# The output-coefficient tables of a state-space mixer: moved from VectorE ahead of pass 1 to GpSimd behind it

## The chip, the cores and the metric

The kernel runs as one program on all 8 cores of a Trainium2 chip. Each core takes half of one prompt sequence and 16 of 128 decode sequences; nothing is exchanged between cores. The time is that of the slowest core, in microseconds. Engines: TensorE (PE), VectorE (DVE), ScalarE (ACT), GpSimd (POOL) and SyncE (SP), which issues transfers.

## The reference

One layer of a decoder: an input projection, then a pooling mixer on half of the channels and a state-space (S5) mixer on the other half, an output projection with a layer norm, cross-attention with a layer norm, and a gated MLP with a layer norm. What matters here is the state-space mixer:

```python
lam_bar = jnp.exp(lam * dt)
b_bar = ((lam_bar - 1.0) / lam)[:, :, None] * lax.complex(b_re, b_im)
c = lax.complex(c_re, c_im)
bu = jnp.einsum('gnc,btgc->btgn', b_bar, uf)
bu = bu.at[:, 0].add(lam_bar[None] * h0)
_, h = lax.associative_scan(_ssm_combine, (a, bu), axis=1)
y = jnp.real(jnp.einsum('gcn,btgn->btgc', c, h)) + d_skip * uf
z = jax.nn.gelu(y)
out = z * jax.nn.sigmoid(z @ w_glu + b_glu)
```

There are 64 groups of 16 channels and 64 complex states. The recurrence over 2048 time steps is h[t] = lam_bar * h[t-1] + bu[t].

## The kernel before

The kernel runs its phases in series: input projection and pooling (`phase1`, `phase2`), the tables of the state-space mixer (`phase3_tables`), the mixer (`phase3_main`), its gate (`phase3_glu`), output projection, attention, MLP.

Time is cut into 128 chunks of 16 steps. `phase3_tables` computes `PWre`, `PWim`, the powers -15 to 16 of lam_bar for 32 pairs of groups on 128 partitions (a pair of groups x 64 states). From them it builds two kinds of tables in bf16. `Xre`/`Xim` are powers times the input coefficients (`BBre`, `BBim`): 4 triples of two products and one addition or subtraction, each of 2048 elements per partition, on GpSimd, by way of the buffers T2 and T3. `Yre`/`Yim` (called YimN in the trace) are powers times the output coefficients `cre`, `cim` and `ncim` = -cim: 8 triples of 2176 elements, on VectorE, by way of T0 and T1. Behind the X products GpSimd also copies 12 small vectors of powers into `COEF` and `L16`.

`phase3_main` has three stages. **Pass 1** goes over the 64 groups: GpSimd builds a tile D4 (called D in the trace) for every pair of groups from COEF, TensorE multiplies it with X into BCT, transposes the input UU into UT, and multiplies the two into the chunk sums `SP`, which ScalarE and VectorE empty from PSUM by turns. X is read in pass 1, Y is not. The **recurrence** over the 128 chunks follows on VectorE: three instructions a step (TW, TT, CUR, the last adding a column of SP), two buffers CUR by turns, and a copy of the new state back into SP on GpSimd (key SPo). After it ScalarE converts SP into the bf16 tile `SBF`, while VectorE takes the decode states `H0t` through two complex products (`cmul`). **Pass 2** goes over the 64 groups again: TensorE multiplies X with Y, GpSimd copies Y into the tile CCP, TensorE multiplies UT and SBF, and ScalarE applies the gelu.

The order on each engine is the order in which the Python code emits operations for it. Waits come from keys: an operation names what it reads (`r`) and writes (`w`), and `FW` derives a semaphore wait from each. Where memory is used again under another name, `fw.retire(old, new)` makes the new key wait for all users of the old. So SP (at the address of T0 to T3) waits for the users of T0 to T3:

```python
fw.retire(["T0", "T1", "T2", "T3"], ["SP"])
fw.op("pool", "memset", w=["SP"], ap=SP[:, :, :, 0], constant=0.0)
```

All computing helpers (`tt`, `ts`, `fw.op`) record their instructions on line 86, and `copy` on lines 190 (ScalarE) and 192 (others), so tiles, not lines, tell operations apart.

Of the kernel before, what the change touches and what calls it, by code (L numbers as in the profile page):

```python
# [18 lines left out]
CH = 16  # L19
# [187 lines left out]
OFF_BT = 70656 + 35328  # L207
OFF_WS = 141312
# [242 lines left out]
class KernSSM:  # L451
# [10 lines left out]
    def phase3_tables(self):  # L462
        fw = self.fw
# [23 lines left out]
        PWre = self.PWre = self.misc("PWre", [128, 32, 33], F32)  # L487
        PWim = self.PWim = self.misc("PWim", [128, 32, 33], F32)
# [8 lines left out]
        Yre = self.Yre = self.sb("Yre", [128, 32, 17, CH], BF16, OFF_AT)  # L497
        Yim = self.Yim = self.sb("YimN", [128, 32, 17, CH], BF16, OFF_AT + 17408)
# [5 lines left out]
        e = "dve"  # L504
        S = lambda n: ["sm_" + n]
# [31 lines left out]
        self.tt(e, sm["kre"], sm["kre"], sm["den"], ALU.mult, S("kre") + S("den"), S("kre"))
        self.tt(e, sm["kim"], p1im, sm["lre"], ALU.mult, PW + S("lre"), S("kim"))
        self.tt(e, sm["dt"], sm["nre"], sm["lim"], ALU.mult, S("nre") + S("lim") + S("kre"), S("dt"))
# [4 lines left out]
        t2 = T[1][:, 0:512].rearrange("p (g c) -> p g c", c=CH)  # L544
        self.tt(e, t1, bc_c(sm["kre"]), sm["bre"], ALU.mult, S("kre") + S("bre") + PW, ["T0"])
        self.tt(e, t2, bc_c(sm["kim"]), sm["bim"], ALU.mult, S("kim") + S("bim") + PW, ["T1"])
        self.tt(e, sm["BBre"], t1, t2, ALU.subtract, ["T0", "T1"], S("BBre"))
# [4 lines left out]
        for h in range(2):  # L552
            gs = slice(16 * h, 16 * h + 16)
            v1 = T[2][:, 0:2048].rearrange("p (g s c) -> p g s c", s=8, c=CH)
            v2 = T[3][:, 0:2048].rearrange("p (g s c) -> p g s c", s=8, c=CH)
# [3 lines left out]
            bbim = sm["BBim"][:, gs, :].unsqueeze(2).to_broadcast([128, 16, 8, CH])  # L559
            rr = PW + S("BBre") + S("BBim")  # L560
            for (o_, x1, y1, x2, y2, op) in ((Xre, npre, bbre, npim, bbim, ALU.subtract),
# [1 line left out]
                self.tt("pool", v1, x1, y1, ALU.mult, rr + ["X"], ["T2"])  # L563
                self.tt("pool", v2, x2, y2, ALU.mult, rr + ["X"], ["T3"])
                self.tt("pool", o_[:, gs], v1, v2, op, ["T2", "T3"], ["X"])
        for h in range(4):
            gs = slice(8 * h, 8 * h + 8)
            v1 = T[0][:, 0:2176].rearrange("p (g s c) -> p g s c", s=17, c=CH)
            v2 = T[1][:, 0:2176].rearrange("p (g s c) -> p g s c", s=17, c=CH)
            ppre = PWre[:, gs, 16:33].unsqueeze(3).to_broadcast([128, 8, 17, CH])  # L570
            ppim = PWim[:, gs, 16:33].unsqueeze(3).to_broadcast([128, 8, 17, CH])
            bc_s = lambda v: v[:, gs, :].unsqueeze(2).to_broadcast([128, 8, 17, CH])
            rr = PW + S("cre") + S("cim") + S("ncim")
            for (o_, x1, y1, x2, y2) in ((Yre, ppre, bc_s(sm["cre"]), ppim, bc_s(sm["cim"])),
                                         (Yim, ppre, bc_s(sm["ncim"]), ppim, bc_s(sm["cre"]))):
                self.tt(e, v1, x1, y1, ALU.mult, rr + ["YT"], ["T0"])
                self.tt(e, v2, x2, y2, ALU.mult, rr + ["YT"], ["T1"])
                self.tt(e, o_[:, gs], v1, v2, ALU.subtract, ["T0", "T1"], ["YT"])
        for t, mi in ((0, 16 + 15), (1, 16 + 7)):
            cv = COEF[:, :, 4 * t:4 * t + 4]  # L580
            self.copy("pool", cv[:, :, 0], PWre[:, :, mi], PW, ["COEF"])
# [7 lines left out]
        self.dbg("PWre", PWre, PW)  # L589
        self.dbg("PWim", PWim, PW)  # L590
        self.dbg("Xre", Xre, ["X"], BF16)
        self.dbg("Yre", Yre, ["YT"], BF16)
        self.dbg("YimN", Yim, ["YT"], BF16)
        self.dbg("BBre", sm["BBre"], S("BBre"))


# [24 lines left out]
class KernSSM2:  # L621
    def phase3_main(self, stop=None):
        fw = self.fw
        UU, UUs = self.UU, self.UUs
        Xre, Xim, Yre, Yim = self.Xre, self.Xim, self.Yre, self.Yim
# [21 lines left out]
        SP = self.sb("SP", [128, 2, 32, K1 + 1], F32, OFF_SP)  # L647
# [64 lines left out]
        if stop == "pass1":  # L712
            self.dbg("SP", SP, ["SP"])
            return
        e = "dve"
        fw.op(e, "memset", r=["WSR"], w=["CUR0"], ap=CUR[0], constant=0.0)
        fw.op(e, "memset", r=["WSR"], w=["CUR1"], ap=CUR[1], constant=0.0)
# [4 lines left out]
        for k in range(128):  # L722
            c0, c1 = CUR[k % 2], CUR[(k + 1) % 2]
            k0, k1 = "CUR%d" % (k % 2), "CUR%d" % ((k + 1) % 2)
            win = _b.AP(tensor=c0.tensor, offset=c0.offset, ap=[list(c0.ap[0]), [32, 2], [32, 2], [1, 32]])
            self.tt(e, TW, L4, win, ALU.mult, ["L16", k0], ["TT0"])
            self.tt(e, TT[2][:, 0:2, :], TW[:, 0, :, :], TW[:, 1, :, :], ALU.add, ["TT0"], ["TT2"])
            self.tt(e, c1.rearrange("p (r c) g -> p r c g", r=2),
                    TT[2][:, 0:2, :].unsqueeze(1).to_broadcast([128, 2, 2, 32]),
                    SP[:, :, :, k + 1].unsqueeze(1).to_broadcast([128, 2, 2, 32]), ALU.add, ["TT2", "SP"], [k1])  # L730
            self.copy("pool", SP[:, :, :, k + 1], c1[:, 0:2, :], [k1], ["SPo"])
        fw.dma("sp", None, "p_ssm", r=["CUR0"], out=p_ssm, in_=CUR[0][:, 0:2, :])
        H0 = self.sb("H0", [128, 2, 32, 16], F32, OFF_SP - 0 + 0) if False else None
        h0t = self.sb("H0t", [128, 2, 32, 16], F32, OFF_BT + 17664)
        tq = [self.sb("TQ%d" % i, [128, 32, 16], F32, OFF_BT + 17664 + 4096 + 2048 * i) for i in range(3)]
        allsm = ["sm_" + n for n in ("bre", "bim", "cre", "cim", "BBre", "BBim", "ncim", "lre", "lim", "lstep",
                                     "dt", "a", "th", "den", "nre", "kre", "kim")]
        fw.retire(allsm, ["H0t", "TQ"])
        fw.dma("sp", None, "ld_h0", w=["H0t"], out=h0t, in_=h0_d)
        PWre, PWim = self.PWre, self.PWim  # L740
# [3 lines left out]
        PW = ["PWre", "PWim"]  # L744

        def cmul(out_re, out_im, are, aim, bre_, bim_, rk, wk):
            self.tt(e, tq[0], are, bre_, ALU.mult, rk + ["TQ"], ["TQ"])
            self.tt(e, tq[1], aim, bim_, ALU.mult, rk + ["TQ"], ["TQ"])
            self.tt(e, tq[2], are, bim_, ALU.mult, rk + ["TQ"], ["TQ"])
            self.tt(e, out_re, tq[0], tq[1], ALU.subtract, ["TQ"], wk)  # L750
            self.tt(e, tq[0], aim, bre_, ALU.mult, rk + ["TQ"], ["TQ"])
            self.tt(e, out_im, tq[2], tq[0], ALU.add, ["TQ"], wk)

        cmul(SPS[:, 0], SPS[:, 1], n12re, n12im, h0t[:, 0], h0t[:, 1], PW + ["H0t", "WSR"], ["SPS"])
        cmul(h0t[:, 0], h0t[:, 1], l16re, l16im, SPS[:, 0], SPS[:, 1], PW + ["SPS"], ["H0t"])
        self.tt(e, h0t, h0t, SP[:, :, :, 129:K1 + 1], ALU.add, ["H0t", "SP"], ["H0t"])
        fw.dma("sp", None, "s_ssm", r=["H0t"], out=s_ssm, in_=h0t)
        self.copy("act", SBF[:, :, :, 0:128], SP[:, :, :, 0:128], ["SP", "SPo", "WSR"], ["SBF"])
        self.copy("act", SBF[:, :, :, 128:K1], SPS, ["SPS"], ["SBF"])
        self.dbg("SP", SP, ["SP", "SPo"])  # L760
# [4 lines left out]
        for i in range(2):  # L765
            d = {}
# [85 lines left out]
class KernRest:  # L852
# [67 lines left out]
    def phase3_glu(self):  # L920
        fw = self.fw
# [38 lines left out]
        self.sg_off = [self.a2_off(1024) for i in range(2)]  # L960
        SG = [self.sb("SG%d" % i, [128, 512], BF16, self.sg_off[i]) for i in range(2)]
        ABT = self.ABT
        fw.retire(["H0t", "TQ"], ["ABT%d" % m for m in range(8, 16)])
        sgi = [0]

        def epi(mo, banks):
# [510 lines left out]
```

How the kernel before makes its waits and increments, by code:

```python
                def body(e, mine=mine, ename=ename):  # L128
                    waited = {}
                    for o in mine:
                        need = {}
                        for d in o.deps:
                            sem, val = ops[d].sig
                            key = id(sem)
                            if waited.get(key, 0) >= val:
                                continue
                            if key not in need or need[key][1] < val:
                                need[key] = (sem, val)
                        for key, (sem, val) in need.items():
                            e.wait_ge(sem, val)
                            waited[key] = val
                        ins = o.fn(e)
                        if o.sig is not None:
                            ins.then_inc(o.sig[0], 16 if o.is_dma else 1)
                    if ename == final_wait_eng:
                        for k in dma_keys:
                            e.wait_ge(dsem[k], dcnt[k])
```

## Time and profile before

| | us |
|---|---|
| timed runs | 3112.88 and 3289.03, median 3200.95 |
| profiled execution | 3104.42, its span on the slowest core 3102.8 |
| spans of the eight cores | 3054.4 to 3102.8 |
| TensorE busy (core 0) | 2137.8, 69% |
| VectorE busy | 1199.5, 39% |
| ScalarE busy | 652.1, 21% |
| GpSimd busy | 486.2, 16% |

The profile shows one execution on its slowest core, core 0. Times in its rows are microseconds from the start of the span. A row of the timeline has start, duration, engine, line, operation, output<-inputs, shapes, and in brackets how long the engine was idle before it and what ended that. The duration of a GpSimd or VectorE instruction includes time for which it stood still after its start.

### The profile page before, as it was taken

How to read it: one execution, taken by the hardware profiler on the slowest of the kernel's cores; microseconds unless marked ns; L12 is line 12 of the kernel's file. 1: busy time of each engine (PE TensorE's matmuls, PEld its weight loads, DVE VectorE, ACT ScalarE, POOL GpSimd, SP SyncE). 2: the span in 40 equal slices, each digit the busy share in tenths (PEclk: the TensorE clock that was granted, in tenths of full speed). 3: DMA queues.
4: the chain of work that ended last, by engine and by line, in shares of the span. 5: the costliest groups of instructions: out<-in, count | busy, mean ns of one | idle time of the engine just before them, and what ended most of it. 6: DMA issues, size and time to landing. Idle time of an engine off the chain costs nothing.

```text
span 3102.8 us, 42436 instructions; the slowest of 8 cores (3054.4 to 3102.8 us)
## 1 busy us (share of the span) xinstructions
PE 2137.8 (69%) x14584; PEld 1145.9 (37%) x14584; DVE 1199.5 (39%) x2691; ACT 652.1 (21%) x1371; POOL 486.2 (16%) x623
## 2 busy tenths in 40 slices
PE   1994202910696970679654793499999999999980
PEld 1872101600243430444422341244444444444440
DVE  0122287367562235000433226433433334333457
ACT  0110110300352022111422112233213031230122
POOL 0001257333340102100011002100000000000012
PEclk9997655555587985889855697799999999999995
DMA  9218500000006402964179820345344444444322
GB/s 157 38 5 40 34 0 0 1 1 1 15 2 173 82 1 41 187 126 77 20 126 169 155 42 0 62 63 83 59 80 70 69 67 65 76 63 72 59 39 117
DMA packets 178161, 196.49 MB, mean 63 GB/s; under 512 B 130208, under 2 KB 135200, under 8 KB 176928
## 3 DMA queue, kind: packets, MB, share of 16 engines
q0 software_dynamic: 44608, 165.54, 31.8%
q1 hardware_dynamic: 133344, 28.25, 6.8%
q8 instruction: 121, 1.98, 0.3%
q14 instruction: 88, 0.72, 0.1%
HBM read 343.69 MB, written 15.61 MB: 116 GB/s over the span
## 4 chain that ended last, share of the span: by engine, by line
PE 55%; DVE 18%; DMA 15%; issue 5%; ACT 3%; another core or an unknown queue 2%; DVEq 1%; POOL 1%; ACTq 0%; POOLq 0%; SPq 0%
PE psb L86 48%; DVE LNT L86 5%; PE psb L278 4%; DMA ws<-kTs 3%; DMA Es<-poolT 3%; DVE T L86 3%; DMA GS<-convT 2%; PE psbf L86 2%; DVE CUR L86 2%; DMA p_mem_v<-STG 1%; DVE TW L86 1%; DMA ws<-w_k 1%; DVE SM L86 1%; DMA ws<-w_out 1%
## 5 line engine op out<-in xcount | busy, mean ns | idle before, releaser
L86 PE MATMUL psb<-AT,ws 128*128 128x512 bf16 (+1 forms) x5760 | 910.1, 321 | 99.9 <-DMA ws<-w_gate 83.8
L86 PEld LDWEIGHTS psb<-AT,ws 128*128 128x128 bf16 x5760 | 445.7, 98 | 563.2 <-issue 115.9
L86 PE MATMUL psb<-ACTG,ws 128*128 128x512 bf16 (+1 forms) x2112 | 334.8, 320 | 13.3 <-DVE RT L86 9.1
L86 PEld LDWEIGHTS psb<-ACTG,ws 128*128 128x128 bf16 x2112 | 163.5, 98 | 183.7 <-issue 21.4
L86 DVE SCALAR_TENSOR_TENSOR CA<-GE,CW,CA 128x975 f32<-128x975 f32 (+3 forms) x176 | 133.7, 760 | 135.3 <-ACT CA L86 121.5
L86 DVE TENSOR_TENSOR RT<-RT,psb 128x512 f32<-128x512 f32 (+1 forms) x240 | 128.6, 537 | 131.1 <-PE psb L86 110.8
L86 PE MATMUL psbf<-CST,UU 128*128 128x128 bf16 x256 | 46.3, 278 | 176.4 <-DVE P2UT L192 174.1
L86 DVE SCALAR_TENSOR_TENSOR RT<-RT,psb 128x512 f32<-128x512 f32 x144 | 77.3, 537 | 232.6 <-PE psb L86 220.8
L278 PE MATMUL psb<-ws,XA 128*128 128x256 bf16 x1024 | 114.6, 276 | 64.6 <-DMA ws<-w_in_s 64.6
L278 PEld LDWEIGHTS psb<-ws,XA 128*128 128x128 bf16 x1024 | 100.9, 99 | 77.9 <-issue 65.3
L86 PE MATMUL psb<-ABT,ws 128*128 128x512 bf16 (+1 forms) x768 | 122.2, 323 | 8.6 <-DMA ws<-w_out 8.6
L86 PE MATMUL psb<-D,Xre 64*128 64x128 bf16 x128 | 31.8, 297 | 131.6 <-POOL D L86 131.6
L86 ACT ACTIVATE BTt<-RT 128x1104 bf16<-128x1104 f32 x48 | 50.6, 1112 | 326.0 <-PE psb L86 219.9
L192 DVE CAST UE<-psb 128x512 bf16<-128x512 f32 x88 | 41.1, 467 | 195.9 <-ACT PCV L190 190.2
L190 ACT ACTIVATE GE<-psb 128x512 f32<-128x512 f32 x88 | 56.0, 636 | 275.7 <-PE psb L86 270.8
L86 PE MATMUL psb<-MT,ws 128*128 128x256 bf16 x256 | 36.2, 311 | 107.7 <-DMA ws<-w_k 107.7
L86 DVE TENSOR_REDUCE SM<-psb 4x1 f32<-4x256 f32 (+2 forms) x100 | 41.0, 410 | 179.0 <-PE psb L86 178.7
L86 PE MATMUL psb<-ws,BTt 128*4 128x256 bf16 x256 | 64.4, 405 | 55.5 <-DMA ws<-kTs 55.5
L86 PEld LDWEIGHTS psbf<-CST,UU 128*128 128x128 bf16 x256 | 16.6, 107 | 208.9 <-issue 208.9
L86 POOL TENSOR_SCALAR AT<-LNT,GB 128x1104 bf16<-128x1104 f32 x48 | 60.7, 1266 | 205.9 <-DVE LNT L86 205.9
L239 POOL DMA_DIRECT2D ws<-w_down x48 | 25.7, 537 | 409.0 <-PE psb L86 409.0
L86 ACT ACTIVATE RT<-LNT,GB 128x1104 f32<-128x1104 f32 x48 | 62.8, 1307 | 122.2 <-DVE LNT L86 122.2
(216 smaller groups left out, 2805.2 us busy)
## 6 DMA issues: line engine op xcount, KB each, us to landing
ws<-w_gate POOLq DMA_DIRECT2D x22, 1024.0 KB, 9.0
ws<-w_up POOLq DMA_DIRECT2D x22, 1024.0 KB, 9.5
ws<-w_down POOLq DMA_DIRECT2D x40, 512.0 KB, 5.8
ws<-kTs POOLq DMA_DIRECT2D x16, 1024.0 KB, 16.0
ws<-vs POOLq DMA_DIRECT2D x16, 1024.0 KB, 13.9
RT<-xr SPq DMA_DIRECT2D x4, 2208.0 KB, 33.2
yT<-RT SPq DMA_DIRECT2D x4, 2208.0 KB, 6.6
XA<-xa POOLq DMA_DIRECT2D x4, 2048.0 KB, 35.6
```

The costliest lines, as they stand in the source:

```text
L86: fn = lambda e, name=name, kw=kw: getattr(e, name)(**kw)
L190: self.fw.op("act", lambda e: e.activation(out=out, in_=in_, func=AF.Copy), r=r, w=w)
L192: self.fw.op(eng, lambda e: e.tensor_copy(out=out, in_=in_), r=r, w=w)
L239: self.fw.dma("pool", lambda e: e.dma_start(out=dst, in_=src, max_dma_last_dim=8192), key, w=[key])
L278: fw.op("pe", lambda e, ps=ps, kc=kc, s=s, W=W: e.matmul(ps[:, 0:256], XA[:, kc, s, :], W[:, kc, :], start=(kc == 0), stop=(kc == KC - 1)) ...
```

## The change

The 8 triples for Yre and Yim are taken out of `phase3_tables` and put, on GpSimd, into `phase3_main` between pass 1 and the recurrence. They use two new buffers YV0 and YV1 in memory that SBF takes later, and SBF waits for their last use. The copy of the state into SP in each step of the recurrence goes from GpSimd to ScalarE. As the output coefficients (`cre`, `cim`, `ncim`) are now needed longer, `H0t` and the buffers TQ lie on the memory of `bre`, `bim`, `BBre` and `BBim` alone, TQ has two buffers instead of three, and `cmul` has its six instructions in another order.

```diff
--- before.py
+++ after.py
@@ phase3_tables
+        self.sm = sm
...
-        for h in range(4):
-            gs = slice(8 * h, 8 * h + 8)
-            v1 = T[0][:, 0:2176].rearrange("p (g s c) -> p g s c", s=17, c=CH)
-            v2 = T[1][:, 0:2176].rearrange("p (g s c) -> p g s c", s=17, c=CH)
-            ppre = PWre[:, gs, 16:33].unsqueeze(3).to_broadcast([128, 8, 17, CH])
-            ppim = PWim[:, gs, 16:33].unsqueeze(3).to_broadcast([128, 8, 17, CH])
-            bc_s = lambda v: v[:, gs, :].unsqueeze(2).to_broadcast([128, 8, 17, CH])
-            rr = PW + S("cre") + S("cim") + S("ncim")
-            for (o_, x1, y1, x2, y2) in ((Yre, ppre, bc_s(sm["cre"]), ppim, bc_s(sm["cim"])),
-                                         (Yim, ppre, bc_s(sm["ncim"]), ppim, bc_s(sm["cre"]))):
-                self.tt(e, v1, x1, y1, ALU.mult, rr + ["YT"], ["T0"])
-                self.tt(e, v2, x2, y2, ALU.mult, rr + ["YT"], ["T1"])
-                self.tt(e, o_[:, gs], v1, v2, ALU.subtract, ["T0", "T1"], ["YT"])
@@ phase3_main, behind pass 1
+        YV = [self.sb("YV%d" % i, [128, 8, 17, CH], F32, OFF_WS + 8704 * i) for i in range(2)]
+        smk = lambda n: ["sm_" + n]
+        for h in range(4):
+            gs = slice(8 * h, 8 * h + 8)
+            ppre = self.PWre[:, gs, 16:33].unsqueeze(3).to_broadcast([128, 8, 17, CH])
+            ppim = self.PWim[:, gs, 16:33].unsqueeze(3).to_broadcast([128, 8, 17, CH])
+            bc_s = lambda v: v[:, gs, :].unsqueeze(2).to_broadcast([128, 8, 17, CH])
+            rr = ["PWre", "PWim"] + smk("cre") + smk("cim") + smk("ncim")
+            for (o_, y1, y2) in ((Yre, self.sm["cre"], self.sm["cim"]), (Yim, self.sm["ncim"], self.sm["cre"])):
+                self.tt("pool", YV[0], ppre, bc_s(y1), ALU.mult, rr + ["WSR"], ["YV0"])
+                self.tt("pool", YV[1], ppim, bc_s(y2), ALU.mult, rr + ["WSR"], ["YV1"])
+                self.tt("pool", o_[:, gs], YV[0], YV[1], ALU.subtract, ["YV0", "YV1"], ["YT"])
@@ phase3_main, in each step of the recurrence
-            self.copy("pool", SP[:, :, :, k + 1], c1[:, 0:2, :], [k1], ["SPo"])
+            self.copy("act", SP[:, :, :, k + 1], c1[:, 0:2, :], [k1], ["SPo"])
@@ phase3_main, behind the recurrence
-        tq = [self.sb("TQ%d" % i, [128, 32, 16], F32, OFF_BT + 17664 + 4096 + 2048 * i) for i in range(3)]
+        tq = [self.sb("TQ%d" % i, [128, 32, 16], F32, OFF_BT + 17664 + 8192 + 2048 * i) for i in range(2)]
...
-            self.tt(e, tq[2], are, bim_, ALU.mult, rk + ["TQ"], ["TQ"])
             self.tt(e, out_re, tq[0], tq[1], ALU.subtract, ["TQ"], wk)
-            self.tt(e, tq[0], aim, bre_, ALU.mult, rk + ["TQ"], ["TQ"])
-            self.tt(e, out_im, tq[2], tq[0], ALU.add, ["TQ"], wk)
+            self.tt(e, tq[0], are, bim_, ALU.mult, rk + ["TQ"], ["TQ"])
+            self.tt(e, tq[1], aim, bre_, ALU.mult, rk + ["TQ"], ["TQ"])
+            self.tt(e, out_im, tq[0], tq[1], ALU.add, ["TQ"], wk)
...
+        fw.retire(["YV0", "YV1"], ["SBF"])
```

On VectorE, at the end of the tables, this stood before (T_64 and T_65 are the buffers T0 and T1, the sm_ tiles the coefficients):

```order
L86 TENSOR_SCALAR sm_ncim<-sm_cim 128x512
L86 TENSOR_TENSOR T_64<-PWre,sm_cre 128x2176
L86 TENSOR_TENSOR T_65<-PWim,sm_cim 128x2176
L86 TENSOR_TENSOR Yre<-T_64,T_65 128x2176
L86 TENSOR_TENSOR T_64<-PWre,sm_ncim 128x2176
L86 TENSOR_TENSOR T_65<-PWim,sm_cre 128x2176
L86 TENSOR_TENSOR YimN<-T_64,T_65 128x2176
```

In the changed kernel this stands there; the copies are those of the first groups of pass 1:

```order
L86 TENSOR_SCALAR sm_ncim<-sm_cim 128x512
L192 COPY UT_101<-psbf 128x2x128
L192 CAST BCT_105<-psb 128x256
L192 COPY UT_106<-psbf 64x16
L192 COPY UT_101<-psbf 128x2x128
L192 COPY SP<-psb 128x2x144
```

All 24 product instructions have left VectorE. On GpSimd, at the end of pass 1, the last tiles D were followed by the copies of the recurrence:

```order
L86 TENSOR_TENSOR D_102<-COEF,CST 128x512
L86 TENSOR_TENSOR D_107<-COEF,CST 128x512
L192 COPY SP<-CUR_109 128x64
L192 COPY SP<-CUR_108 128x64
L192 COPY SP<-CUR_109 128x64
```

In the changed kernel they are followed by the first of the 24 product instructions (YV_114 and YV_115 are YV0 and YV1):

```order
L86 TENSOR_TENSOR D_102<-COEF,CST 128x512
L86 TENSOR_TENSOR D_107<-COEF,CST 128x512
L86 TENSOR_TENSOR YV_114<-PWre,sm_cre 128x2176
L86 TENSOR_TENSOR YV_115<-PWim,sm_cim 128x2176
L86 TENSOR_TENSOR Yre<-YV_114,YV_115 128x2176
L86 TENSOR_TENSOR YV_114<-PWre,sm_ncim 128x2176
L86 TENSOR_TENSOR YV_115<-PWim,sm_cre 128x2176
```

The 128 copies now stand on ScalarE, behind its last copies of pass 1.

## Rows read from the trace of the kernel before

**Rows 1.** The page, first part: busy time, share of the span, instructions.

```profile
PE 2137.8 (69%) x14584; PEld 1145.9 (37%) x14584; DVE 1199.5 (39%) x2691; ACT 652.1 (21%) x1371; POOL 486.2 (16%) x623
```

**Rows 2.** Windows: stretch, length, busy (count) of PE, PEld, DVE, ACT, POOL, clock, DMA.

```profile
392.00:521.20 129.20, 0.00 (x0) 0.00 (x0) 119.58 (x58) 6.10 (x8) 98.45 (x27) 0.51 0.00 0
521.20:628.00 106.80, 105.03 (x708) 65.32 (x708) 35.97 (x114) 36.66 (x112) 33.33 (x33) 0.50 0.01 1
628.00:786.40 158.40, 0.76 (x4) 0.25 (x3) 115.23 (x385) 0.02 (x1) 53.32 (x128) 0.50 0.00 1
803.00:985.00 182.00, 164.81 (x1134) 79.08 (x1134) 80.07 (x272) 77.43 (x213) 53.44 (x137) 0.74 0.16 41
```

**Rows 3.** The chain of waits, from 410 to 530 us: start, us, what.

```profile
518.54 2.44 DVE YimN L86
521.20 1.05 POOL D L86
```

**Rows 4.** Timeline of GpSimd, from the X products to the first D.

```profile
418.33 5.83 POOL L86 TENSOR_TENSOR T<-PWre,sm_BBre 128x2048 f32<-128x2048 f32 x1 [51.83 <-DVE sm_ncim L86]
...
491.40 2.44 POOL L192 COPY COEF<-PWre 128x32 f32<-128x32 f32 x1
...
521.08 0.21 POOL L86 MEMSET SP<- 128x64 f32 x1 [2.00 <-DVE YimN L86]
```

**Rows 5.** Timeline of VectorE: Y products beside GpSimd's, and later ones.

```profile
450.65 6.53 DVE L86 TENSOR_TENSOR T<-PWre,sm_cre 128x2176 f32<-128x2176 f32 x1
...
468.93 6.53 DVE L86 TENSOR_TENSOR T<-PWre,sm_ncim 128x2176 f32<-128x2176 f32 x1
...
498.75 2.43 DVE L86 TENSOR_TENSOR T<-PWre,sm_ncim 128x2176 f32<-128x2176 f32 x1
...
506.18 2.43 DVE L86 TENSOR_TENSOR T<-PWre,sm_cre 128x2176 f32<-128x2176 f32 x1
```

**Rows 6.** Timeline in phase 1: a small VectorE copy beside GpSimd, and alone.

```profile
308.72 1.93 POOL L348 TENSOR_TENSOR E<-E 128x990 f32<-128x990 f32 x1 [26.78 <-DVE E L192]
308.81 1.87 DVE L192 COPY PPS<-E 128x15 f32<-128x15 f32 x1
...
329.39 0.17 DVE L192 COPY PPS<-E 128x15 f32<-128x15 f32 x1
```

**Rows 7.** Timeline of one step of the recurrence.

```profile
640.29 0.29 DVE L86 TENSOR_TENSOR TW<-L,CUR 128x128 f32<-128x128 f32 x1
640.31 0.42 POOL L192 COPY SP<-CUR 128x64 f32<-128x64 f32 x1 [0.79 <-DVE CUR L86]
...
641.01 0.38 DVE L86 TENSOR_TENSOR CUR<-TT,SP 128x128 f32<-128x128 f32 x1
641.50 0.29 DVE L86 TENSOR_TENSOR TW<-L,CUR 128x128 f32<-128x128 f32 x1
```

**Rows 8.** Timeline: a D product with a PSUM copy, the last D, the first step.

```profile
527.82 1.04 POOL L86 TENSOR_TENSOR D<-COEF,CST 128x512 bf16<-128x512 f32 x1 [2.48 <-PE psb L86]
...
528.32 0.29 DVE L192 COPY UT<-psbf 128x256 bf16<-128x256 bf16 x1 [0.55 <-PE psbf L86]
...
618.97 1.04 POOL L86 TENSOR_TENSOR D<-COEF,CST 128x512 bf16<-128x512 f32 x1 [2.21 <-PE psb L86]
...
628.09 0.29 DVE L86 TENSOR_TENSOR TW<-L,CUR 128x128 f32<-128x128 f32 x1
```

**Rows 9.** Groups of GpSimd instructions by shape: count, busy us, mean ns, idle before.

```profile
L86 POOL TENSOR_TENSOR D<-COEF,CST 128x512 bf16<-128x512 f32 x32 | 33.3, 1043 | 65.5 <-PE psb L86 65.5
...
L351 POOL TENSOR_TENSOR E<-E 128x520 f32<-128x520 f32 x1 | 1.3, 1286 | 0.1
...
L351 POOL TENSOR_TENSOR E<-E 128x65 f32<-128x65 f32 x2 | 0.6, 302 | 0.3
```

**Rows 10.** Windows of 803 to 900 us, core 1.

```profile
803.00:900.00 97.00, 94.36 (x696) 46.61 (x695) 62.58 (x214) 53.16 (x161) 42.30 (x107) 0.92 0.01 4
```

**Rows 11.** Windows of 803 to 900 us, core 2.

```profile
803.00:900.00 97.00, 93.20 (x447) 38.45 (x448) 41.18 (x145) 34.56 (x104) 30.60 (x75) 0.50 0.02 6
```

More of the change, by code:

```diff
@@ L591, in phase3_tables @@
         self.dbg("Xre", Xre, ["X"], BF16)
-        self.dbg("Yre", Yre, ["YT"], BF16)
-        self.dbg("YimN", Yim, ["YT"], BF16)
         self.dbg("BBre", sm["BBre"], S("BBre"))
@@ L734, in phase3_main @@
         h0t = self.sb("H0t", [128, 2, 32, 16], F32, OFF_BT + 17664)
-        tq = [self.sb("TQ%d" % i, [128, 32, 16], F32, OFF_BT + 17664 + 4096 + 2048 * i) for i in range(3)]
-        allsm = ["sm_" + n for n in ("bre", "bim", "cre", "cim", "BBre", "BBim", "ncim", "lre", "lim", "lstep",
-                                     "dt", "a", "th", "den", "nre", "kre", "kim")]
+        tq = [self.sb("TQ%d" % i, [128, 32, 16], F32, OFF_BT + 17664 + 8192 + 2048 * i) for i in range(2)]
+        allsm = ["sm_" + n for n in ("bre", "bim", "BBre", "BBim")]
         fw.retire(allsm, ["H0t", "TQ"])
@@ L962, in phase3_glu @@
         ABT = self.ABT
-        fw.retire(["H0t", "TQ"], ["ABT%d" % m for m in range(8, 16)])
+        fw.retire(["H0t", "TQ"] + ["sm_" + n for n in self.sm], ["ABT%d" % m for m in range(8, 16)])
         sgi = [0]
```

## The prediction

> **What bounds the kernel now.** I read the counts by engine first: TensorE is busy 69% of the 3102.8 us span and no engine is full [rows 1], so the shares decide nothing and the question is which stage waits for what. The table by stage answers it for the stretch that the change touches [rows 2]. From 392 to 521.2 us TensorE does nothing: VectorE is busy 119.6 of 129.2 us with the tables and GpSimd 98.5. From 521.2 to 628 us runs pass 1, led by TensorE. From 628 to 786.4 us the 128-step recurrence runs on VectorE alone, 385 instructions, and TensorE stands still again. So in this stretch VectorE, then TensorE, then VectorE carry the path, and all other stages follow in series. The chain of waits says the same: it runs through VectorE's products to the last one at 518.54, and only then to GpSimd's first D tile at 521.20 [rows 3]. The tile SP of pass 1 lies on the memory of T0..T3, so GpSimd's memset of SP at 521.08 waits for the last YimN product, and every D tile stands behind it in GpSimd's order [rows 4].
>
> The reader should see one more thing in the rows of the two engines. GpSimd's 12 products for X (2048 elements) take 5.8 us and more each [rows 4], and VectorE's products for Y (2176 elements) take 6.5 us while GpSimd works but 2.43 us once it has finished [rows 5]. VectorE's triple (two products and a subtraction) repeats after 468.93 - 450.65 = 18.28 us beside GpSimd, and after 506.18 - 498.75 = 7.43 us later. The difference, 10.85 us, is one GpSimd triple. They do not overlap at all: they take turns. A tiny instruction fares no better: VectorE's copy into PPS (15 elements) takes 0.17 us alone and 1.87 us when GpSimd's 1.93 us addition started 0.09 us before it [rows 6]. I take from this that an SBUF operation of VectorE and one of GpSimd exclude each other for the whole instruction.
>
> **The change, part by part.**
>
> (1) Y leaves VectorE; its 24 instructions no longer stand before pass 1. What is late next is GpSimd: its X products, 12 small copies, the memsets, then the first D. X alone: a triple costs 10.85 us of turns by the difference above. A D product, whose operands also repeat elements, takes 1.04 us for 512 elements [rows 9]; GpSimd's plain additions give 0.30 us for 65 and 1.29 us for 520 elements [rows 9], so about 0.16 us fixed and 2.16 ns per element. With 0.16 fixed, D runs at 1.72 ns per element, so an X product is 0.16 + 2048 x 1.72 = 3.7 us; a subtraction at the plain rate is 4.6 us; the triple is 12.0 us. Between 10.85 and 12.0 I take 11.5: four triples, 46 us, so X ends at 418.3 + 46 = 464.3 (now 491.4 [rows 4]). The 12 copies took 27 us beside VectorE (491.4 to 518.5) and at 0.3 us each, like the 65-element addition, take 3.6. Memsets and handover: 0.9 us. First D at 468.8 instead of 521.2: **gain 52 us**. Bounds: 10.85 per triple gives 55 us; all three instructions at the plain rate (4.6 us each, 14.1 with gaps) and copies of 0.42 us give 41 us.
>
> (2) Pass 1 itself (107 us) keeps its instructions; its D tiles had no VectorE rival on SBUF before or after. Nothing.
>
> (3) Y enters GpSimd's queue behind the last D tile. That D starts at 618.97 and ends at 620.0; the recurrence starts at 628.09 [rows 8]. In these 8.1 us VectorE only empties PSUM, and such a copy (528.32, 0.29 us) ran at its usual 0.29 us inside a D product of GpSimd (527.82 to 528.86) [rows 8]; so 8 us of Y are hidden. The rest meets the recurrence. A step of it is three VectorE instructions of 128 or 64 elements, each reading SBUF twice, 1.21 us in all (640.29 to 641.50) [rows 7]. If they take turns as in [rows 5, 6], each GpSimd instruction lets about one VectorE instruction pass. The recurrence then advances some 22 instructions, seven steps, while GpSimd finishes, and is late by GpSimd's time. A Y triple is 2176/2048 of an X triple: 10.85 becomes 11.5, 12.0 becomes 12.7; I take 11.8. Eight triples are 94 us, less 8 hidden: **loss 86 us**. Bounds: 84 us at 11.5; at the plain rate 3 x (0.16 + 2176 x 2.16 ns) = 14.6 per triple, 117 - 8 = 109 us. Should the rule of turns fail, the loss is nothing (a rival below).
>
> The Trainium skill prices this otherwise: its page "GPSIMD Engine Reference", section on elementwise cycle accounting, gives 4497 ns for an addition of 2048 fp32 elements, where the pair of turns leaves 10.85/3 = 3.6 us here. By that figure, as an estimate, Y would cost 24 x 4.8 - 8 = 107 us and X alone 54 us, and the change some 63 us in all. I keep the rows for the products, since their operands repeat.
>
> (4) The 128 copies of the state into SP move to ScalarE. Beside GpSimd's copy (0.42 us) the step is 1.21 us [rows 7], and VectorE's instructions are 115.23 / 385 = 0.30 us on average with 0.1 us from one to the next, which accounts for all of it [rows 2]; the copy costs VectorE nothing now. ScalarE is idle there (0.02 us busy in 158.4 [rows 2]), and its result is read only when the state is converted after the last step. Had the copies stayed behind Y on GpSimd, CUR would not have come free; moved, they cost 0. If a ScalarE copy took over a step, 1.2 us, it would be on the path; other ScalarE copies of 256 to 512 elements are far below that in the same stretch (77.43 us for 213 in the later stage, 0.36 each [rows 2]). Bound 0 to 5 us.
>
> (5) cmul with two buffers has the same six instructions, chained by one key as before. SBF now also waits for Y; Y ends near 576 + 86 + 22 x 0.3 = 669 us, the recurrence far later. The first Y matmuls of pass 2, which now run before the recurrence, wait too, with nothing but pass 2 behind them. All hidden, 0; they would cost only if Y ended after the recurrence.
>
> Sum: -52 + 86 = +34, and 1 us for (4) and (5): +35. The recurrence starts at about 576 instead of 628 and ends at 821 instead of 786. Against the profiled execution's 3104.4 us (its span is 3102.8, 1.6 us around it) that is **3140 us**. The two timed runs are 3112.9 and 3289.0, median 3201; the profiled one is 0.3% under the lower. My forecast is for an execution like those two of 3104 to 3113 us.
>
> **Rivals.**
> A, the forecast: turns, with GpSimd's own time for Y laid onto the recurrence. The turns of [rows 5, 6] speak for it, with long and with tiny instructions. With its bounds from +29 (84 - 55) to +53 (94 - 41): 3133 to 3157.
> B, all of GpSimd's products run at the plain rate: 109 - 41 = +68, 3172 us, slower. Place: the 24 Y instructions; it decides once they average over (62 + 41 + 8) / 24 = 4.6 us. For it: the plain additions of [rows 9]; against it: D and the turns of 10.85 us, where three plain ones would be 13.8.
> C, overlap works, because small instructions slip between: -52 us, 3052. For it: the copies of [rows 7] do not stretch VectorE's step. Against it: [rows 6], and that a GpSimd instruction of 3.8 us leaves no gap.
> D, TensorE's clock in pass 2. From 803 to 900 us core 1 had 0.92 granted and 696 matmuls, core 2 had 0.50 (the lower level, 1.2 GHz) and 447 [rows 10, 11]. Pass 2 has 64 x 13 = 832; at 0.217 against 0.139 us each the two differ by 65 us at most. TensorE now stands idle some 245 instead of 174 us before it. If that makes the slowest core rise later by half of this, +30 comes on top: 3170 us. Against it: the idle time of 158 us at 0.50 [rows 2] already leaves the clock at its lower level, so more idleness can't lower it. Luck of the other sign gives -15.
> E, the change does not do what it says (D still waits for VectorE): the order of instructions excludes it; no VectorE product stands ahead of pass 1.
>
> **How the numbers follow.** Chances: A 0.66, B 0.10, C 0.09, D 0.12 and 0.03 for the rest. Likeliest 3140. The range must hold A, most of B and D, with 10 us for the scatter of the clock: 3100 to 3178; C is left out. About 2%, or 62 us, is what a measurement of this kernel tells from no change: from 3104 that is slower above 3166, reached by B, by D and by A's upper edge with bad clock: 0.22. Faster by 2% needs C with a lucky clock: 0.04. Within 2%: 0.74.
>
> **What the profile of after would show.** The first D near 469 us; X products of 3.6 to 4.6 us; 24 GpSimd instructions of about 4 us from 568 to 669 us, with only about one VectorE instruction each between them, of recorded lengths near 4 us; then steps of 1.21 us; the conversion of SP near 821 us. I am wrong if steps of 1.2 us run beside the Y products (then C), if Y takes over 113 us (B), or if the stretch to the conversion is late by 35 us but the total is not (D).

## The result and the profile after

| | before | after |
|---|---|---|
| timed runs, median | 3113.75 us (10) | 3152.63 us (11) |
| ratio after/before | | 1.0111, 95% interval 1.0074 to 1.0149 |
| profiled execution: spans of the eight cores | 3054.4 to 3102.8 us | 3114.0 to 3132.7 us |
| last coefficient (sm_ncim) to the first D tile | 103.5 us | 54.1 us |
| first D tile to the conversion of SP into SBF | 265.3 us | 350.3 us |

The change made the kernel 1.1% slower, about 35 us. The ratios here and below leave out executions in which one die ran at a lower clock, which the medians contain. In the later sets of runs, on two chips, the kernel before had medians of 3100.9 to 3117.0 us, so each kernel is compared with the kernel before of its own set, by ratio. The two stretches in the table are the measure of what follows: they end where the prediction's steps end, and each is the same on all eight cores of a profile within 0.7 us, while the spans of these cores differ by 19 to 48 us. The first got 49.4 us shorter, the second 85.0 us longer, +35.6 us in sum.

The table by stage of the changed kernel, on its slowest core, core 2 (stretch, length, busy and count of PE, PEld, DVE, ACT, POOL, granted clock, DMA share, GB/s), has pass 1, then the time in which GpSimd makes Y, then the rest of the recurrence; [rows 2] is its counterpart:

```profile
476.90:584.20 107.30, 104.66 (x704) 65.25 (x704) 36.09 (x115) 36.68 (x112) 41.28 (x36) 0.50 0.00 1
584.20:678.30 94.10, 0.00 (x0) 0.00 (x0) 91.49 (x23) 2.21 (x7) 92.03 (x22) 0.50 0.00 0
678.30:827.50 149.20, 1.59 (x7) 0.52 (x7) 108.65 (x363) 38.13 (x122) 0.00 (x0) 0.50 0.00 0
```

In the middle stretch VectorE counts as busy for 91.49 of 94.1 us, but it runs 23 instructions there, where 363 fit into the 149 us after it. Busy is not working: the timeline of GpSimd and VectorE shows the two in turns.

```profile
596.71 4.77 POOL L86 TENSOR_TENSOR YimN<-YV,YV 128x2176 bf16<-128x2176 f32 x1
601.62 3.89 POOL L86 TENSOR_TENSOR YV<-PWre,sm_cre 128x2176 f32<-128x2176 f32 x1
605.47 3.89 POOL L86 TENSOR_TENSOR YV<-PWim,sm_cim 128x2176 f32<-128x2176 f32 x1
609.51 4.77 POOL L86 TENSOR_TENSOR Yre<-YV,YV 128x2176 bf16<-128x2176 f32 x1
```

```profile
596.91 4.71 DVE L86 TENSOR_TENSOR TW<-L,CUR 128x128 f32<-128x128 f32 x1
601.73 3.87 DVE L86 TENSOR_TENSOR TT<-TW 128x64 f32<-128x64 f32 x1
605.70 3.90 DVE L86 TENSOR_TENSOR CUR<-TT,SP 128x128 f32<-128x128 f32 x1
...
678.49 0.23 DVE L86 TENSOR_TENSOR TT<-TW 128x64 f32<-128x64 f32 x1
678.82 0.38 DVE L86 TENSOR_TENSOR CUR<-TT,SP 128x128 f32<-128x128 f32 x1
```

Each VectorE instruction starts 0.1 to 0.25 us behind a GpSimd instruction (601.73 and 601.62) and ends 0.1 us behind its end (601.73 + 3.87 = 605.60, and 601.62 + 3.89 = 605.51). The same TT takes 3.87 us there and 0.23 us at 678.49, after the last product; with the copies alone moved it takes 0.22 (640.51, below). One step of the recurrence (596.91 to the next TW at 609.71) takes 12.8 us instead of 1.21. GpSimd is not slowed: its triple takes 609.51 - 596.71 = 12.80 us, and it takes the same in a later run in which VectorE does not wait for it (597.58 - 584.78 = 12.80, below). That VectorE's instruction of 0.2 to 0.4 us fits into the start or the end of GpSimd's is how I read this; no run shows where in it.

Ahead of pass 1 the X products now run alone. Before, beside VectorE, the first product took 5.83 us [rows 4] and the subtraction 6.49:

```profile
430.13 6.49 POOL L86 TENSOR_TENSOR Xre<-T,T 128x2048 bf16<-128x2048 f32 x1
```

In the changed kernel:

```profile
423.38 3.68 POOL L86 TENSOR_TENSOR T<-PWre,sm_BBre 128x2048 f32<-128x2048 f32 x1 [51.92 <-DVE sm_ncim L86]
427.03 3.67 POOL L86 TENSOR_TENSOR T<-PWim,sm_BBim 128x2048 f32<-128x2048 f32 x1
430.85 4.50 POOL L86 TENSOR_TENSOR Xre<-T,T 128x2048 bf16<-128x2048 f32 x1
435.48 3.68 POOL L86 TENSOR_TENSOR T<-PWre,sm_BBim 128x2048 f32<-128x2048 f32 x1
...
471.59 0.24 POOL L192 COPY COEF<-PWre 128x32 f32<-128x32 f32 x1
```

The last line is the first of the 12 small copies: 0.24 us, where [rows 4] had 2.44 beside VectorE's Y products. So a GpSimd copy with one input takes turns too.

### The profile page after: what moved, and what is told of

Its sections match the earlier page's. It is cut to its first block, busy times and chain, and to the rows that moved or that the text cites. A ratio compares the mean times of both kernels' runs of the same rounds, so it can differ in the third digit from the quotient of the medians.

```text
span 3132.7 us, 42253 instructions; the slowest of 8 cores (3114.0 to 3132.7 us)
## 1 busy us (share of the span) xinstructions
PE 2121.2 (68%) x14402; PEld 1145.9 (37%) x14584; DVE 1183.6 (38%) x2667; ACT 692.7 (22%) x1499; POOL 484.8 (15%) x519
## 4 chain that ended last, share of the span: by engine, by line
PE 56%; DVE 17%; DMA 15%; issue 5%; another core or an unknown queue 2%; POOL 2%; ACT 2%; DVEq 1%; POOLq 0%; ACTq 0%; SPq 0%
PE psb L86 49%; DVE LNT L86 5%; PE psb L278 4%; DMA ws<-kTs 3%; DMA Es<-poolT 3%; DVE CUR L86 2%; DMA p_mem_kT<-STG 2%; DVE TW L86 2%; PE psbf L86 2%; DVE TT L86 2%; DMA p_mem_v<-STG 1%; DMA ws<-w_out 1%; DVE SM L86 1%; POOL T L86 1%
## 5 line engine op out<-in xcount | busy, mean ns | idle before, releaser
L86 PE MATMUL psb<-AT,ws 128*128 128x512 bf16 (+1 forms) x5645 | 900.0, 320 | 105.2 <-DMA ws<-w_gate 83.4
## 6 DMA issues: line engine op xcount, KB each, us to landing
XA<-xa POOLq DMA_DIRECT2D x4, 2048.0 KB, 34.5
```

The lines of the kernel that those rows point to most:

```text
L86: fn = lambda e, name=name, kw=kw: getattr(e, name)(**kw)
```

## The experiments

The theory was that of the prediction: on SBUF, GpSimd's products and VectorE's instructions take turns, so Y's own time is laid onto the recurrence. The rivals were that something else made the stretch longer, and, later, which of VectorE's instructions take turns at all.

### The copies alone

```diff
 (kernel before)
-            self.copy("pool", SP[:, :, :, k + 1], c1[:, 0:2, :], [k1], ["SPo"])
+            self.copy("act", SP[:, :, :, k + 1], c1[:, 0:2, :], [k1], ["SPo"])
```

> The kernel before with one part of the change alone: the 128 copies of the state into SP go to ScalarE, the Y products stay on VectorE ahead of pass 1. Theory of turns as I priced it: the copy on GpSimd cost VectorE nothing, so a step of the recurrence stays at 1.21 us and the stretch from the first D to the conversion of SP at 265 us, the total within 5 us of the kernel before. Rival: the copy took turns with VectorE too, 0.1 us a step or more; then a step falls to 1.1 us and the stretch by 13 us or more.

Measured: 103.5 us to the first D and 265.3 us to the conversion, both as before. The one run took 3118.65 us. That is more than 5 us from the 3104 us of the profiled kernel before, but the kernel before took 3095 to 3120 us on this chip, so one total says nothing finer than the stretches. A step of the recurrence still takes 1.21 us (core 7):

```profile
640.10 0.32 ACT L190 ACTIVATE SP<-CUR 128x64 f32<-128x64 f32 x1 [0.90 <-DVE CUR L86]
640.11 0.29 DVE L86 TENSOR_TENSOR TW<-L,CUR 128x128 f32<-128x128 f32 x1
640.51 0.22 DVE L86 TENSOR_TENSOR TT<-TW 128x64 f32<-128x64 f32 x1
640.83 0.38 DVE L86 TENSOR_TENSOR CUR<-TT,SP 128x128 f32<-128x128 f32 x1
641.31 0.32 ACT L190 ACTIVATE SP<-CUR 128x64 f32<-128x64 f32 x1 [0.90 <-DVE CUR L86]
```

In the stretches the move of the copies is worth nothing by itself, and costs nothing.

### The copies back behind the Y products

```diff
 (changed kernel)
-            self.copy("act", SP[:, :, :, k + 1], c1[:, 0:2, :], [k1], ["SPo"])
+            self.copy("pool", SP[:, :, :, k + 1], c1[:, 0:2, :], [k1], ["SPo"])
```

> The changed kernel with the 128 copies back on GpSimd, where they stand behind the 24 Y products. CUR can then be overwritten only when all Y products are done, so VectorE makes about 2 steps of the recurrence beside them instead of about 7. Theory of turns: what is lost is only those 5 to 6 steps, some 7 us over the changed kernel, since hardly anything overlapped. Rival, that the recurrence really runs beside the products (and is late for another reason, such as slower instructions): the whole 94 us of the products would be laid onto it once more, or at least several tens of us.

Measured: 356.6 to 357.1 us from the first D to the conversion, 6.5 us more than in the changed kernel (one run, 3157.79 us). VectorE's timeline (core 4) shows it stopped in its second step, with 60 us of waiting for GpSimd's copy, which stands behind the last Y product, and yet hardly anything is lost:

```profile
612.76 3.87 DVE L86 TENSOR_TENSOR TT<-TW 128x64 f32<-128x64 f32 x1
676.89 0.38 DVE L86 TENSOR_TENSOR CUR<-TT,SP 128x128 f32<-128x128 f32 x1 [60.26 <-POOL SP L192]
```

This is the price of the whole overlap: a recurrence that stands still for the rest of the products is 6.5 us worse than one that runs beside them.

### Y on VectorE, at the new place

```diff
 (changed kernel)
-                self.tt("pool", YV[0], ppre, bc_s(y1), ALU.mult, rr + ["WSR"], ["YV0"])
-                self.tt("pool", YV[1], ppim, bc_s(y2), ALU.mult, rr + ["WSR"], ["YV1"])
-                self.tt("pool", o_[:, gs], YV[0], YV[1], ALU.subtract, ["YV0", "YV1"], ["YT"])
+                self.tt("dve", YV[0], ppre, bc_s(y1), ALU.mult, rr + ["WSR"], ["YV0"])
+                self.tt("dve", YV[1], ppim, bc_s(y2), ALU.mult, rr + ["WSR"], ["YV1"])
+                self.tt("dve", o_[:, gs], YV[0], YV[1], ALU.subtract, ["YV0", "YV1"], ["YT"])
```

> The changed kernel with the Y products on VectorE at the same new place, behind pass 1. No GpSimd instruction works on SBUF there, so nothing takes turns, and nothing overlaps either: 24 instructions of 2.43 us, 59 us, instead of the 85 us that the changed kernel lost between the first D and the conversion of SP. Theory of turns: that stretch is 265 + 59 = 324 us (350.6 in the changed kernel), the total 27 us under the changed kernel and about 9 us over the kernel before. Rival, that GpSimd hides a good part of its products: this kernel would be no faster than the changed one.

Measured: 324.5 to 325.0 us (59.4 more than before, 25.6 less than in the changed kernel), a ratio of 1.0035 (1.0004 to 1.0067) to the kernel before, 11 us. To do nothing else on VectorE for 59 us is cheaper than to hide the products on GpSimd.

### Y twice on GpSimd

```diff
 (changed kernel)
-        for h in range(4):
+        for h in (0, 1, 2, 3, 0, 1, 2, 3):
```

> The changed kernel with all 24 Y products computed twice on GpSimd. Theory of turns: the second set comes on top whole, 8 triples of 12.8 us less the 24 VectorE instructions that pass meanwhile (24 x 0.4 = 10 us): 92 us more than the changed kernel, about 3235 us, and some 45 VectorE instructions of about 4 us. Rival, that the recurrence has room beside GpSimd (it lasts 145 us more after the first set): the second set is hidden and costs 0 to 10 us.

Measured: 442.7 to 443.2 us, 92.6 more than in the changed kernel; ratio 1.0389 (1.0338 to 1.044) to the kernel before. The products keep their length, here by shape on GpSimd (core 3; count, busy us, mean ns, idle before):

```profile
L86 POOL TENSOR_TENSOR Yre<-YV,YV 128x2176 bf16<-128x2176 f32 x8 | 38.1, 4764 | 1.1
...
L86 POOL TENSOR_TENSOR YV<-PWim,sm_cim 128x2176 f32<-128x2176 f32 x8 | 31.1, 3890 | 0.0
```

So the price is in proportion to GpSimd's time: 8 x 12.79 = 102.3 us of products, less 8 steps of the recurrence of 1.21 us that pass in the turns, is 92.6. No part of it is a start or an end. (The total that I expected was about 3235 us; the profiled execution took 3234.85, the lowest 3217.46.)

### The recurrence fed from PSUM

Is it every VectorE instruction that takes turns? Between [rows 6] and [rows 8] one with one input in SBUF did, and one that read PSUM did not. The next kernel leaves Y on GpSimd and gives each instruction of the recurrence one SBUF input at most.

```diff
 (changed kernel)
-        T4 = TT[0][:, 0:1, :]
-        TW = self.sb("TW", [128, 2, 2, 32], F32, OFF_WS + 29824 + 1024)
+        PB = self.psum[5]
+        fw.retire(["ps5"], ["TT0", "TT2", "L4P"])
+        L4P = PB[:, 0:128].rearrange("p (w c g) -> p w c g", w=2, g=32)
+        TTP = PB[:, 128:192].rearrange("p (c g) -> p c g", g=32)
+        self.copy(e, L4P, L4, ["L16"], ["L4P"])
+        TW = PB[:, 256:384].rearrange("p (w c g) -> p w c g", w=2, g=32)
...
-            self.tt(e, TW, L4, win, ALU.mult, ["L16", k0], ["TT0"])
-            self.tt(e, TT[2][:, 0:2, :], TW[:, 0, :, :], TW[:, 1, :, :], ALU.add, ["TT0"], ["TT2"])
+            self.tt(e, TW, L4P, win, ALU.mult, ["L4P", k0], ["TT0"])
+            fw.op(e, "tensor_reduce", r=["TT0"], w=["TT2"], out=TTP, in_=TW.rearrange("p w c g -> p c g w"),
+                  axis=AX.X, op=ALU.add)
             self.tt(e, c1.rearrange("p (r c) g -> p r c g", r=2),
-                    TT[2][:, 0:2, :].unsqueeze(1).to_broadcast([128, 2, 2, 32]),
+                    TTP.unsqueeze(1).to_broadcast([128, 2, 2, 32]),
...
+        fw.retire(["TT0", "TT2", "L4P"], ["ps5"])
```

> The changed kernel with the recurrence's instructions fed from PSUM, so that each has at most one input in SBUF: the coefficients L16 are copied into PSUM once, TW is written to PSUM, TT is a sum over pairs (tensor_reduce, one input) from PSUM to PSUM, CUR adds TT in PSUM to a column of SP. Theory 1, turns are taken only by VectorE instructions with two SBUF inputs (or in a fast copy mode): the recurrence runs at its own speed beside the Y products, TW, TT and CUR stay under 0.5 us there, and the stretch from first D to conversion is 265 us plus 0 to 15 us for the other form of TT; the total is about 40 us under the kernel before (3070 us). Theory 2, every VectorE instruction that touches SBUF takes turns, as the one-input copy into PPS did: TW and CUR still take about 4 us beside a Y product and the stretch stays at 335 to 365 us, the total 25 to 50 us over the kernel before.

Measured: 274.7 to 275.2 us from the first D to the conversion; 75 us of the 85 are gone, with the 24 products where they were. The groups by shape of VectorE, 580 to 678 us, beside GpSimd's products (core 5), and below them those of the changed kernel for 584.1 to 678.3 us (core 2):

```profile
L86 DVE TENSOR_TENSOR CUR<-psb,SP 128x128 f32<-128x128 f32 x74 | 27.8, 375 | 8.8 <-DVE psb L86 2.1
L86 DVE TENSOR_TENSOR psb<-psb,CUR 128x128 f32<-128x128 f32 x75 | 22.5, 300 | 8.2 <-DVE CUR L86 0.5
L86 DVE TENSOR_REDUCE psb<-psb 128x64 f32<-128x128 f32 x75 | 22.5, 300 | 8.1 <-DVE psb L86 0.5
```

```profile
L86 DVE TENSOR_TENSOR TW<-L,CUR 128x128 f32<-128x128 f32 x8 | 37.3, 4661 | 1.1 <-DVE CUR L86 0.5
L86 DVE TENSOR_TENSOR CUR<-TT,SP 128x128 f32<-128x128 f32 x7 | 27.3, 3895 | 0.8 <-DVE TT L86 0.2
L86 DVE TENSOR_TENSOR TT<-TW 128x64 f32<-128x64 f32 x7 | 27.0, 3864 | 0.7
```

74 steps instead of 7 fit beside the products (in the names psb is the PSUM buffer: psb<-psb,CUR is TW, the TENSOR_REDUCE is TT). TW with one input in PSUM and one in SBUF takes 0.30 us on the mean, with two SBUF inputs 4.66. CUR, whose second input and whose output are still in SBUF, takes 0.38 instead of 3.90, so it is not the write to SBUF that made it wait. GpSimd is not disturbed either:

```profile
584.78 3.89 POOL L86 TENSOR_TENSOR YV<-PWre,sm_ncim 128x2176 f32<-128x2176 f32 x1
...
597.58 3.89 POOL L86 TENSOR_TENSOR YV<-PWre,sm_cre 128x2176 f32<-128x2176 f32 x1
```

```profile
586.02 0.30 DVE L86 TENSOR_TENSOR psb<-psb,CUR 128x128 f32<-128x128 f32 x1
586.42 0.30 DVE L86 TENSOR_REDUCE psb<-psb 128x64 f32<-128x128 f32 x1
586.83 0.38 DVE L86 TENSOR_TENSOR CUR<-psb,SP 128x128 f32<-128x128 f32 x1
```

Theory 1 holds for the recurrence, theory 2 falls. The profiled execution took 3063.12 us (3070 expected). The ratio comes from a second set:

> The kernel with Y on GpSimd and the recurrence fed from PSUM once more, for its time against the kernel before in undisturbed runs. From its stretches (54.1 and 275.0 us against 103.5 and 265.3) the conversion comes 39.7 us earlier than in the kernel before. Theory 1 expects 3065 us, a ratio of 0.986 to 0.989; if the gain were given back later the ratio would be 0.995 or more.

Measured: ratio 0.9869 (0.9849 to 0.9888), 41 us under the kernel before, whose median in this set was 3117.0 us (the lowest execution took 3070.57, so the 3065 us expected were a few us too low, and the ratio was right); the stretches were 54.1 us and 274.7 to 275.0 us again. The intended overlap exists, once VectorE takes at most one input from SBUF.

### The control: the same recurrence in the kernel before

> The kernel before (Y on VectorE ahead of pass 1), with the recurrence fed from PSUM as in the last one and the 128 copies on ScalarE. It gives the price of that form alone. Both theories: 103.5 us from the coefficients to the first D as before, and 265 us plus what the reduction costs more than the addition, 0 to 0.12 us in each of 128 steps, so 265 to 280 us; the total 0 to 15 us over the kernel before.

Its edit is that of the run before and the ScalarE copies, on the kernel before. Measured: 103.5 and 275.0 us, the same 275 with Y on VectorE ahead of pass 1 as with Y on GpSimd beside the recurrence. So the 9.7 us over 265.3 are mainly the price of the reduction (0.30 for 0.22 us in 128 steps, 10 us), and Y's cost beside this recurrence is 0. The profiled execution took 3108.30 us, 7 us over the median of the kernel before in this set and inside the 0 to 15 expected, but this is one execution, and there is no ratio.

### Y on VectorE inside pass 1

```diff
 (changed kernel; y_ops() yields behind each of the 24 Y instructions, on "dve")
-                self.copy(self.evac_eng(), SP[:, :, g2, 1:K1 + 1],
+                self.copy("dve", SP[:, :, g2, 1:K1 + 1],
...
+        yg = y_ops()
+        self.evac_eng = lambda: "act"
         p1_stageA(0)
         for g in range(G):
             if g + 1 < G:
                 p1_stageA(g + 1)
             p1_stageB(g)
+            if (g + 1) * 24 // 60 > g * 24 // 60:
+                next(yg, None)
+        for _ in yg:
+            pass
+        del self.evac_eng
...
```

> The Y products on VectorE inside pass 1, one of the 24 instructions after every two or three groups, with ScalarE emptying PSUM for BCT and UT and VectorE for SP alone. Pass 1 has VectorE busy 36 of 107 us, so 59 us find room. They take turns with the D products of GpSimd (1.04 us each, 32 of them), which have a buffer of slack. Theory of turns: the first D comes 54 us after the coefficients as in the changed kernel, the recurrence is undisturbed, and the stretch from first D to conversion is 265 us plus 5 to 15 us because ScalarE alone empties BCT and UT; the total 35 to 45 us under the kernel before. Rival, that the D products and the SP copies, delayed by up to 2.4 us each time, hold TensorE up: the stretch is 290 us or more and the gain under 25 us.

Measured: 54.1 and 265.2 to 265.5 us, ratio 0.9825 (0.9794 to 0.9855). The stretch did not grow at all: the 5 to 15 us that I had set down for ScalarE were too many, and so the gain is 54 us of 3101 (45 to 64) where I expected 35 to 45. Here the turns do no harm. They lengthen the D products of GpSimd, 2.54 us on the mean against 1.04 in [rows 9], while VectorE's Y products keep the 2.42 us that they take alone; again the shorter instruction is the one that waits (core 0):

```profile
L86 POOL TENSOR_TENSOR D<-COEF,CST 128x512 bf16<-128x512 f32 x32 | 81.1, 2536 | 19.9 <-PE psb L86 17.0 <-PE psbf L86 0.4 <-POOL D L86 0.4
```

```profile
L86 DVE TENSOR_TENSOR YV<-PWre,sm_cre 128x2176 f32<-128x2176 f32 x4 | 9.7, 2418 | 0.0
```

D still waits 17 us for TensorE in sum; behind the first D, TensorE waited for none in pass 1.

### X on VectorE too

In the kernel with the recurrence fed from PSUM, the X products went from GpSimd to VectorE:

```diff
-                self.tt("pool", v1, x1, y1, ALU.mult, rr + ["X"], ["T2"])
-                self.tt("pool", v2, x2, y2, ALU.mult, rr + ["X"], ["T3"])
-                self.tt("pool", o_[:, gs], v1, v2, op, ["T2", "T3"], ["X"])
+                self.tt("dve", v1, x1, y1, ALU.mult, rr + ["X"], ["T2"])
+                self.tt("dve", v2, x2, y2, ALU.mult, rr + ["X"], ["T3"])
+                self.tt("dve", o_[:, gs], v1, v2, op, ["T2", "T3"], ["X"])
```

> The kernel with Y on GpSimd and the recurrence fed from PSUM, and in addition the 12 X products on VectorE, where they take 2.3 us each instead of 3.7 to 4.5 us. From the coefficients to the first D: 12 x 2.35 = 28 us and some 3 us, 31 us instead of 54. If theory 1 of the recurrence fed from PSUM holds, the total is 23 us under that kernel and 60 us under the kernel before, about 3050 us; under theory 2 it is about the time of the kernel before.

Measured: 28.4 us to the first D (54.1), 275.0 to the conversion, ratio 0.9782 (0.9753 to 0.9811), 68 us under the kernel before. I had expected 31 us and 60: GpSimd's small copies no longer stand behind the X products but are over before them, so the 3 us for them did not come. Then both at once, Y inside pass 1 and X ahead of it, all on VectorE, with the recurrence as it was:

> All products on VectorE, none on GpSimd: Y inside pass 1 as in the run with Y in pass 1, and the 12 X products ahead of it as in the run with X on VectorE. The two earlier runs gave 28.4 us from the coefficients to the first D (103.5 in the kernel before) and 265.4 us from the first D to the conversion (265.3). Theory of turns: both hold together, since nothing of one touches the other, so the conversion comes 75 us earlier than in the kernel before; the total 3025 to 3035 us against 3104, a ratio of 0.975 to 0.979. Rival, that what is saved ahead is given back in pass 2 by a later rise of TensorE's clock or by transfers: the conversion is 75 us earlier but the total less than 60 us under the kernel before.

Measured: 28.4 and 265.5 us, 75 us less than before in the two stretches; ratio 0.978 (0.9758 to 0.9801), the same as its neighbour within the intervals, 68 us of the 3117 us that the kernel before took in that set. The expectation's ratio holds and the rival falls; the 3025 to 3035 us that I had expected were a little too low (the lowest execution took 3036.77), since they started from 3104 and not from 3117. In this set the coefficients themselves came later, 429 to 435 us into the span where they came after 413 to 424 in the others; this lies ahead of everything changed here. The two best kernels can't be told apart; both are 2.2% faster than the kernel before.

## Why the prediction came out as it did

**What bounds the kernel.** Right. The gain of part (1) and the loss of part (3) lie in the two stretches that [rows 2] separates, and outside them nothing can be told from the scatter of the cores: from the conversion to the last copy of the gate's input the eight cores took 146 to 181 us before and 145 to 167 after, from the conversion to the end 2263 to 2316 before and 2288 to 2308 after.

**Part (1), the gain.** Forecast 52 us, measured 49.4. The mechanism was right (GpSimd is next in line; first D at 476.9 - 422.7 = 54.2 us behind the coefficients on core 2). The mis-sized terms: an X triple takes 435.48 - 423.38 = 12.1 us alone, where I had taken 11.5 between 10.85 and 12.0; the four take 471.59 - 423.38 = 48.2 us for 46. The 12 small copies take 4.6 us (471.59 to 476.22) for 3.6. The upper bound, built from the D rows and the plain additions of [rows 9], was right: product 3.68 us (3.7), subtraction 4.50 (4.6). What misled me is the sentence that the two "do not overlap at all". GpSimd's triple of 12.1 us alone and VectorE's of 7.43 would take 19.5 us one after the other, and [rows 5] has 18.28; so 1.25 us of a triple, some 0.4 us for each pair of instructions, do pass side by side (an estimate from these rows), and the difference of 10.85 us was too little for GpSimd's triple by that much.

**Part (3), the loss.** Forecast 86 us, measured 85.0. Products of 3.89 us and subtractions of 4.77 make a triple of 12.79 us in which one step of the recurrence, 1.21 us, passes; the loss is 11.58 us a triple, where I had 11.8, so 92.6 less the 8.2 hidden, 84.4. The 8 us hidden under the end of pass 1 are there as well (Y starts at 576.0, the recurrence at 584.2), and VectorE's copies out of PSUM keep their 0.42 us beside a product:

```profile
576.56 0.42 DVE L192 CAST BCT<-psb 128x256 bf16<-128x256 f32 x1 [0.80 <-PE psb L86]
577.57 0.17 DVE L192 COPY UT<-psbf 64x16 bf16<-64x16 bf16 x1 [0.58 <-ACT UT L190]
```

**Where a step was too broad.** I had taken "that an SBUF operation of VectorE and one of GpSimd exclude each other". For the recurrence as it stands this gave the right number. But the run fed from PSUM shows that VectorE's CUR, with one input and its output in SBUF, does not take turns. The Trainium skill says this more narrowly than I did: in "SBUF — State Buffer", section "Who interferes with whom", a VectorE instruction with two SBUF inputs contends with a GpSimd instruction that reads SBUF, one with at most one does not unless it runs in a two-port mode, and copies can enter such a mode when their operands meet its conditions. The runs agree with the first two parts: 4.66 us for TW with two SBUF inputs, 0.30 with one. The 1.87 us of the one-input copy into PPS [rows 6] would fit the third, but no run here shows in which mode that copy ran, so why it waited stays open. Read closely, that rule named the repair before the change was tried.

**Parts (4) and (5).** Right: 0 for the copies by their own run; and pass 2 begins with its first copy of P2UT 10 to 11 us behind the conversion before and after, so `cmul` and the wait for Y cost nothing. That CUR would not have come free with the copies behind Y is right as well, at 6.5 us. I had not priced that case; it is cheap for the very reason that the overlap is empty.

**The other price.** The Trainium skill, "GPSIMD Engine Reference", section on elementwise cycle accounting, gives 4497 ns for an addition of 2048 fp32 elements. The trace agrees where inputs do not repeat: X's subtraction of that size, with a bf16 output, took 4.50 us. For the products, with repeated operands, the trace has 3.68 us and decides: the sum by that figure of the Trainium skill alone, an estimate of 63 us, was too high by 27 us. Rival B falls too: the 24 Y instructions average 4.18 us, not 4.6.

**The other rivals.** C (overlap) falls for the recurrence as written, by all runs; it comes true in the one fed from PSUM. D (TensorE's clock rising later on the slowest core) is not seen: the longest of the stretches behind the conversion got shorter, 181 to 167 us, though this is one execution each. Its premise had a slip: 174 us of idle TensorE reach to the start of pass 2 and 245 only to the conversion; to the start of pass 2 it is 260 us (584.2 to 843.9 on core 2) against 175. E falls: the first D came 49.4 us earlier.

**The forecast as a whole.** The sum said +35 us on 3104, 3140 us; measured are a ratio of 1.0111, which is +34.5 us on 3104, and a median of 3152.63. The size was right against 3104 us. The step that failed is the one from the sum to the call: "about 2%, or 62 us, is what a measurement of this kernel tells from no change", and with it 0.74 on "within 2%" and 0.22 on slower. The runs showed that a far smaller change can be told: the interval of the ratio is 0.4% to either side, 1.0074 to 1.0149, and the +1.1% that my own sum gave is a clear slowdown, not no change. The sum should have been called slower. The base is part of that step: against the 3201 us that stood as the median of two runs, 3140 us would even read as a gain of 61 us, which is the wrong sense; ten runs gave 3113.75, near the 3104 of the profiled execution from which I had reckoned.

## What to carry to other kernels

Before moving elementwise work from VectorE to GpSimd "beside" VectorE, count VectorE's instructions with two SBUF inputs there. In these runs they took turns with GpSimd's products and additions, and with its copies of one input too (0.24 us alone, 2.44 beside VectorE); the gain by overlap was one short VectorE instruction for each long GpSimd one, and the cost GpSimd's longer time for the same work (102 us of Y for 59 here). To have the overlap, leave VectorE at most one SBUF input by feeding the other from PSUM, or place the work on VectorE itself where it only empties PSUM. A VectorE that is "busy" with a count of instructions far below its neighbour stretch is being blocked, and one look at mean ns by shape tells it.

## What the hardware showed

- A VectorE instruction of 0.22 us took 3.87 us beside a GpSimd product, and VectorE made 22 instructions of the recurrence in 94 us, where 224 of the form with at most one SBUF input went through in 98 us. GpSimd's product kept its 3.89 us in both cases: with short VectorE instructions the loss falls on VectorE alone. Where VectorE's instruction is the longer one the loss falls on GpSimd: D took 2.54 us for 1.04 beside Y products that kept their 2.42 us.
- GpSimd took 3.68 us for a product of 2048 fp32 elements with repeated operands and an fp32 output, 4.50 us for a subtraction of plain ones with a bf16 output; no run separates the repetition from the operation and the output. VectorE took 2.28 and 2.29 us for the same two.
- VectorE's sum of 128 fp32 elements in pairs from PSUM (tensor_reduce) took 0.30 us, the addition of 2 x 64 from SBUF 0.22 us.
- Moving all PSUM copies of BCT and UT to ScalarE, with the Y products on VectorE, did not lengthen pass 1 and the recurrence (265.4 against 265.3 us together), though its ScalarE busy time rose from 36.7 to 60.5 us in 107.
